# Another order of ScalarE's and VectorE's work in the lead of each feed-forward stage

**Profiler page.** How to read it: one execution, slowest core, us unless ns; L and a number is a source line. 1 busy time by engine, 2 the same in 40 slices (tenths; PEclk the granted TensorE clock), 3 DMA queues, 4 the chain that set the end, 5 groups by cost and what they waited for, 6 DMA issues and landing times.

```text
span 2699.4 us, 40708 instructions
## 1 busy us (share of the span) xinstructions
PE 2686.2 (100%) x16180; PEld 2365.8 (88%) x16180; DVE 1815.3 (67%) x2603; ACT 1293.7 (48%) x1942; POOL 57.0 (2%) x59
## 2 busy tenths in 40 slices
PE   9999999999999999999999999999999999999998
PEld 7887888899988888788889998999988877899987
DVE  6944655588854784555568884588854798688843
ACT  5334533455542533643455563365542457555631
POOL 0030000000000003000000000000000000000000
PEclk9999999999999999999999999999999999999999
DMA  4241233233332224133323333233332330233332
GB/s 149 79 128 64 90 97 102 82 118 102 101 101 89 86 79 133 51 98 101 101 84 110 113 93 99 82 117 102 97 105 88 117 114 2 71 118 108 95 102 80
DMA packets 80219, 259.63 MB, mean 96 GB/s; under 512 B 9936, under 2 KB 12368, under 8 KB 79536
## 3 DMA queue, kind: packets, MB, share of 16 engines
q1 hardware_dynamic: 74160, 248.57, 29.3%
q10 hardware_dynamic: 5888, 8.68, 1.2%
HBM read 247.51 MB, written 2.10 MB: 92 GB/s over the span
## 4 chain that ended last, share of the span: by engine, by line
PE 98%; DVE 1%; ACT 1%; issue 0%; ACTq 0%; POOL 0%; DVEq 0%; POOLq 0%
PE bank L484 30%; PE bank L485 30%; PE bank L486 30%; PE bank L1878 1%; PE bank L1856 1%; PE bank L1637 1%; PE bank L1842 1%; PE bank L1653 1%; PE bank L1684 1%; PE bank L1774 0%; PE bank L1665 0%; PE bank L551 0%; PE bank L559 0%; DVE x L836 0%; PE bank L1668 0%
## 5 line engine op out<-in xcount | busy, mean ns | idle before, releaser
L484 PE MATMUL bank<-u_hi,w_hi 128*128 128x512 f32 (+1 forms) x2352 | 799.5, 340 | 0.9 <-DVE w_lo L670 0.9
L485 PE MATMUL bank<-u_lo,w_hi 128*128 128x512 f32 (+1 forms) x2352 | 790.1, 336 | 0.0
L486 PE MATMUL bank<-u_hi,w_lo 128*128 128x512 f32 (+1 forms) x2352 | 789.8, 336 | 0.0
L670 DVE TENSOR_TENSOR w_lo<-raw,w_hi 128x1024 fp32r<-128x1024 f32 x346 | 426.6, 1235 | 450.2 <-ACT w_hi L666 448.4
L666 ACT ACTIVATE w_hi<-raw 128x1024 fp32r<-128x1024 f32 x346 | 364.2, 1054 | 335.8 <-PE bank L486 283.5
L484 PEld LDWEIGHTS bank<-u_hi,w_hi 128*128 128x128 f32 x2352 | 446.6, 190 | 51.9 <-DVE w_lo L670 3.2
L485 PEld LDWEIGHTS bank<-u_lo,w_hi 128*128 128x128 f32 x2352 | 446.6, 190 | 47.2 <-issue 2.4
L486 PEld LDWEIGHTS bank<-u_hi,w_lo 128*128 128x128 f32 x2352 | 446.5, 190 | 46.1
L484 PE MATMUL bank<-cm,w_hi 128*128 128x256 f32 x1152 | 326.0, 283 | 0.0
L485 PE MATMUL bank<-cm,w_hi 128*128 128x256 f32 x1152 | 326.0, 283 | 0.0
L486 PE MATMUL bank<-cm,w_lo 128*128 128x256 f32 x1152 | 326.0, 283 | 0.0
(11 more groups left out here) (319 smaller groups left out, 3602.2 us busy)
## 6 DMA issues: line engine op xcount, KB each, us to landing
raw<-in_weights SPq DMA_DIRECT2D x338, 512.0 KB, 3.4
rx<-in_weights SPq DMA_DIRECT2D x72, 512.0 KB, 3.4
raw<-in_weights SPq DMA_DIRECT2D x48, 256.0 KB, 2.7
raw<-in_weights SPq DMA_DIRECT2D x32, 384.0 KB, 3.0
rot_s<-rot_in ACTq DMA_DIRECT2D x32, 128.0 KB, 2.3
q_s<-q_in ACTq DMA_DIRECT2D x52, 64.0 KB, 2.9
x<-in_x SPq DMA_DIRECT2D x4, 512.0 KB, 6.5
ret_mask<-in_ret_mask SPq DMA_DIRECT2D x2, 1024.0 KB, 6.3
```

The source lines that it names most:

```text
L484: nc.tensor.matmul(out, st_hi, mv_hi, start=first, stop=False, skip_group_check=onto)
L485: nc.tensor.matmul(out, st_hi, mv_lo, start=False, stop=False, skip_group_check=onto)
L486: return nc.tensor.matmul(out, st_lo, mv_hi, start=False, stop=last, skip_group_check=onto)
L670: nc.vector.tensor_tensor(w_lo[:, bl.slot(p), :], raw[:, bl.raw(p), :], w_hi[:, bl.slot(p), :].bitcast(F32), ALU.subtract).then_inc(lo_spl ...
```

**Starting point.**

| what | value |
|---|---|
| time, median of 3 runs (lowest to highest) | 2701.51 us (2701.17 to 2701.62) |
| time of the profiled execution | 2701.17 us |
| its span | 2699.4 us |
| TensorE (PE) busy | 2686.2 us |
| VectorE (DVE) busy | 1815.3 us |
| ScalarE (ACT) busy | 1293.7 us |
| chain that ended last | PE 98%, DVE 1%, ACT 1% |
| VectorE busy between 545 and 575 us, in the lead of the first stage | 29.31 of 30 us |
| one float32 silu of a 128x512 tile on ScalarE (L983) | 0.63 us |
| one 128x512 copy of the input (L987), in a row of four | 2.55 us for four |
| start to start of 512-column matmuls, at 9.11 us and 9.34 us of the trace | 0.23 us |

**Reference program.**

```python
def rms_norm(x, w):
    xf = x.astype(jnp.float32)
    y = xf * lax.rsqrt(jnp.mean(xf * xf, axis=-1, keepdims=True) + EPS)
    return (y * w.astype(jnp.float32)).astype(x.dtype)

def swiglu(h, w_gate, w_up, w_down):
    return (jax.nn.silu(h @ w_gate) * (h @ w_up)) @ w_down
...
h = rms_norm(x, norm_ffn_pre[layer])
f = swiglu(h, w_ffn_gate[layer], w_ffn_up[layer], w_ffn_down[layer])   # 1024 -> 2816 -> 1024
x = x + rms_norm(f, norm_ffn_post[layer]).astype(x.dtype)
```

**Change tried.** Two lists of calls are put in another order, one in ScalarE's program (`act_ffn`) and one in VectorE's (`dve_ffn`); they run once in each of the four feed-forward stages. No instruction is added, removed or resized, and TensorE's program is the same. On ScalarE the copies `u_whole` move from ahead of the statistics of the norm to behind the first and second `lead_silu`, and the rounding of the combinations moves back. On VectorE `combine` and `combined_low` move behind the `lead_up` and split calls beside them.

```diff
-            u_whole(0, 4)
             act_split(act, bl, 1 + AHEAD)
-            u_whole(4, 6)
             act_split(act, bl, 2 + AHEAD)
-            u_whole(6, KD)
             act_rsqrt(act, pre, li, f)
             lead_silu(0)
+            u_whole(0, KH)
+            lead_silu(1)
             act_split(act, bl, 3 + AHEAD)
-            lead_silu(1)
+            u_whole(KH, KD)
             act_split(act, bl, 4 + AHEAD)
+            lead_silu(2)
+            split_ahead(-1, PRODUCTS)
             combined_high(N1)
             combined_high(MINUS_Z)
-            split_ahead(-1, PRODUCTS)
-            combined_high(T3)
-            combined_high(T4)
-            lead_silu(2)
             split_ahead(-1, PRODUCTS + 1)
             lead_silu(3)
             split_ahead(-1, PRODUCTS + 2)
+            combined_high(T3)
+            combined_high(T4)
...
             lead_gate(0)
-            combine(N1)
             lead_up(0)
             lead_gate(1)
             dve_split(dve, bl, 3 + AHEAD)
+            lead_up(1)
+            dve_split(dve, bl, 4 + AHEAD)
+            combine(N1)
             combine(MINUS_Z)
-            lead_up(1)
-            combine(T3)
-            dve_split(dve, bl, 4 + AHEAD)
-            combine(T4)
             lead_gate(2)
             split_ahead(-1, PRODUCTS)
-            combined_low(N1)
-            combined_low(MINUS_Z)
+            combine(T3)
+            combine(T4)
             lead_up(2)
             sum_weights(0)
             split_ahead(-1, PRODUCTS + 1)
+            combined_low(N1)
+            combined_low(MINUS_Z)
             lead_gate(3)
+            split_ahead(-1, PRODUCTS + 2)
             combined_low(T3)
-            split_ahead(-1, PRODUCTS + 2)
             combined_low(T4)
             lead_up(3)
```

**Outcome.** New time over old: 1.0145, so slower.

The changed kernel takes 2740.61 us (median; 2740.28 to 2740.96) against 2701.44 us: ratio 1.0145, 95% interval 1.0128 to 1.0163. It is slower by 39.2 us.

The account below looks back on a forecast made before the run. TensorE was taken to bound the kernel: about 7.6 us of standing in each of four stages, 30 us, gives 2732, and up to 11 us of slow starts 2743. Most of that was expected: 2740 us, between 2726 and 2750.

Parts of the forecast that it names:

- That nothing could be won: Whole kernel: TensorE bounds it and hardly ever waits, so the change wins nothing worth naming and can only add waits.
- The slack: Second Strassen product: 0.87 us between the end of lead_up(3)'s multiplication at 572.55 us and the product's start at 573.42.
- The five holes: VectorE's list up to lead_up(3): five waits for ScalarE, 9.0 us idle in sum; TensorE then stands about 7.6 us per stage.
- The clock: TensorE behind each of four pauses: slow start of up to 2.8 us, up to 11 us in all, most of it expected.
- The step that took the price from the start-up: Program start: twenty warm-up matmuls took 7.39 us against 4.6 at the later pitch, read as up to 2.8 us per pause.
- The way to no slowdown: VectorE's list: waits shrink because ScalarE has idle time too, and the slack holds; 2701.5 us, chance of the same 0.04.

**Why the prediction was right, and where its terms were off.**

The prediction said 2740 us, between 2726 and 2750; the changed kernel takes 2740.61 us, 39 us more than the 2701.5 us of before.

**The main cause.** In each of the four feed-forward stages the second Strassen product needs the PSUM bank that the last multiplication of VectorE's list (`lead_up(3)`) empties. The new order makes VectorE wait for ScalarE five times ahead of it, so this multiplication ends at 581.07 us of the trace instead of 572.55, and TensorE, which bounds the kernel, stands for 7.5 us in each stage, 30.0 us in all; behind each pause it then runs at half clock for a while, some 8 us in all. With this multiplication and its gate put forward in VectorE's list, and everything else of the change left in place, the kernel took 2707.7 us and the waits were 4.9 us in all.

**That nothing could be won.** The prediction said that TensorE hardly ever waits, so that other engines' order can only add waits. TensorE had been busy for 2686.2 of 2699.4 us, and none of the runs was faster than the kernel before.

**The slack.** It was read as 0.87 us, the time between the end of the bank's last reader and the start of the product. This was the deciding number: VectorE could be late by no more than that, and by some 0.7 us in fact, as TensorE started 0.15 us behind the release. It was late by 8.4 us in its stage (572.55 to 581.07 us, less the 0.14 us by which the changed trace entered the stage later).

**The five holes.** The prediction put VectorE's idle time at 1.3, 2.6, 1.7, 1.7 and 1.7 us, 9.0 in all; the trace has 1.19, 2.56, 1.58, 1.65 and 1.64, 8.6 in all, each ended by ScalarE. The sum was 0.4 us too long, yet the wait came out at 7.5 against a predicted 7.6 us: the prediction left out a small opposite term, and that the two nearly cancel is luck. Two instructions of VectorE in a row overlap a little in the trace (those of 1024 elements take 1.22 us and start 1.14 us apart); an instruction that has to wait starts only behind the end of the last, so a hole costs 0.08 us more than its idle time. Five holes against one before make four times 0.08, 0.3 us. That this is the term was worked out from the timelines and not tried by itself.

**Which half did it.** VectorE's new list with ScalarE's old one took 2732.6 us, so it costs 31 of the 39 us by itself. The changed kernel with only ScalarE's copies of the input put back ahead of the norm took 2730.3 us, so their place is worth 10 us. ScalarE's new list with VectorE's old one was not run, so what ScalarE's order costs by itself stays open. Why VectorE's order costs so much is read from the trace of the run with it alone, not tried call by call. VectorE hands work to ScalarE and then at once wants the result: in the first stage it stands 1.18 us for the first silu, 0.47 and 1.48 us for rounded weights, 1.72 us for the third silu, and 1.64 us for weights that ScalarE rounds only after the silu of `lead_gate(3)`. The 1.48 and the 1.72 us arise because ScalarE first rounds combinations that VectorE now makes later.

**The clock.** The prediction added up to 11 us, because twenty matmuls at the start of the program had taken 7.39 us where 4.6 us belong to the later pitch, and expected most of it. In the changed kernel the granted clock was 1.00 before the pause, 0.50 behind it (1.2 GHz), and the 256-column matmuls started 0.21 us apart instead of 0.12. With thirty extra matmuls in the pause, the clock stayed at 1.00 and the kernel took 2732.5 us, 8.1 us less. The Trainium skill, page "TensorE: Matmul & The Clock Gate", section "What's actually happening", says that the throttled clock is the default and activity releases it, with half and full rate as the only states; this trace agrees, with stretches at 0.50 and 1.00, two pitches of the matmuls, and a clock that fell while TensorE stood and rose while it worked. The step that took the price from the start-up was mis-sized: a pause cost 2.0 us, where the start-up was read as 2.8. Part of that was the reading, as 7.39 us run to the end of the last matmul and 0.23 us from start to start; in the same trace the next matmul started 7.23 us after the first of the twenty, which leaves 2.6. That 2740 us lies within 1 us of the measured time is luck: it stands for some 8 of the 11 us, and no row of the prediction says how much of them would come.

**The way to no slowdown**, in which ScalarE's idle time would shrink VectorE's waits, did not come about: ScalarE had idle time (1292 of 2738 us busy), but it stood at other places than VectorE's needs, for instance 4.3 us ahead of the third silu, itself a wait for VectorE.

**What to carry to other kernels.**

With strictly ordered lists, ask of each call which later call of another engine waits for it, and how much earlier it is done now: 0.87 us of slack at one bank release decided here over 39 us, at unchanged busy times of VectorE and ScalarE. A call that frees a buffer for the bounding engine belongs ahead of calls whose results are wanted later, and two engines that hand work back and forth need something to do between the handing over and the taking back. Price a pause of TensorE with the clock behind it: here 2.0 us on top of 7.5, and, by TensorE's busy time, no less on top of 4.9.

**What was not expected of the hardware.**

The price of a pause in clock did not grow with its length. From the first feed-forward stage to the end TensorE was busy 9.1 us longer than before with four pauses of 7.5 us, and 9.7 us longer with four of 4.9 us, in the kernel with the copies put back ahead of the norm. In that kernel's first stage the granted clock was still 1.00 from 577 to 578 us and fell only in the last 0.88 us of the pause (mean 0.86); the matmuls behind it then ran at 0.50 up to 582 us, more than 3 us. So what the clock costs lies in the matmuls behind a pause, even where the clock falls only at its end. (Both sums hold 0.16 us for each pause, the end of the last matmul ahead of it, which the next one otherwise covers.) Behind a pause of 1.2 us, in the kernel with `lead_up(3)` put forward, the granted clock stayed at 1.00 and the matmuls kept their 0.12 us pitch.
